# An early stick-breaking group in the first block's attention, and two Fourier input pairs inside the differential attention's loop

### What is the reference?

```python
def _mixing(h, w_in, ...):                      # first block, 256 tokens
    p = h @ w_in
    qa, ka, va, qi, ki, wi, qb, kb, vb, qc, kc, vc = jnp.split(p, _split_points(), axis=-1)
    ...                                         # norms and rotary embedding of a, i and c
    oa = _dsa(qa, ka, va, qi, ki, wi)           # 4 heads, keys chosen by an index (top 64)
    ob = _stick_breaking(qb, kb, vb)            # 4 heads
    oc = _swa_sinks(qc, kc, vc, sinks)          # 8 heads, 2 key heads, window 128
    o = _rms(jnp.concatenate([oa, ob, oc], axis=2), g_out)
    return o.reshape(B, L, MIX_WIDTH) @ w_o

# stick-breaking, one block of 128 queries
z = jnp.einsum('bqhd,bshd->bhqs', qn, k) * scale
log_keep = jnp.where(strict, jax.nn.log_sigmoid(-z), 0.0)
log_between = lax.cumsum(log_keep, axis=3, reverse=True) - log_keep
a = jnp.where(strict, jnp.exp(jax.nn.log_sigmoid(z) + log_between), 0.0)
ob = jnp.einsum('bhqs,bshd->bqhd', a, v)

# second block: 8 heads of differential attention, and a Fourier branch
w = p[:, :, 0] - lam * p[:, :, 1]               # p = softmax(q k), two maps per head
o_b = jnp.einsum('bhqk,bhkv->bhqv', w, v)
y_b = diffattn_out(o_b, subln_w, lam_init) * jax.nn.silu(bz)
y_c = fourier_mix(cu) * jax.nn.silu(cz)         # cu: 4 groups of 256 columns
```

### What was edited?

In the first block the columns of w_in are put in another order: ki and ka share the beginning, qb and kb stand before kc, and qc and qa come last. The scores of b are made between the projection's units (into the banks of the index scores), and its masks, logarithms, scans and first exponentials as well; two of the four top-k rounds that stood there move into the attention. The tiles of b are then the first that are turned and multiplied. The rotations and norms follow the new order.

In the second block the units of bz and cu form one run of 16 units. Two of the four cu pairs are made inside the loop, block of 128 tokens by block, in the bank that the gate units use; ScalarE copies each block out, and VectorE adds and subtracts two copies. After the loop there are two pairs where there were four, each followed by four head turns.

```diff
-KEY_I, VALUES, QUERY_C, QUERY_A = 2, 4, 10, 14
+KEY_I, VALUES, STICK, QUERY_C, QUERY_A = 2, 4, 8, 14, 18
-TILES = [("c0", 0), ("b", 0), ("c0", 1), ("b", 1), ("c1", 0), ("c1", 1), ("a", 0), ("a", 1)]
+TILES = [("b", 0), ("b", 1), ("c0", 0), ("c0", 1), ("c1", 0), ("c1", 1), ("a", 0), ("a", 1)]
...
+    def loop_work(l):
+        if l:
+            first_tile = {1: ("z", 1), 3: ("z", 2), 4: ("z", 3), 5: ("c", 0), 7: ("z", 4), 9: ("z", 5),
+                          10: ("c", 1), 12: ("z", 6), 14: ("z", 7)}
+        else:
+            first_tile = {1: ("z", 1), 4: ("z", 2), 7: ("z", 3), 10: ("c", 0), 14: ("z", 4), 17: ("z", 5),
+                          20: ("c", 1), 24: ("z", 6), 27: ("z", 7)}
+        out = {}
+        for f, (kind, x) in first_tile.items():
+            for part in range(len(unit_cuts(l)) if kind == "z" else per_head(l)):
+                out[f + part] = kind, x, part
+        return out
...
# TensorE, second block
+            def folded_block(y, part):
...
+                for k in range(KC):
+                    pe.matmul(out, H2[:, 0, k, cut], WH[:, both, k, :], start=(k == 0), stop=False)
+                    pe.matmul(out, H2[:, 0, k, cut], WL[:, both, k, :], start=False, stop=False)
+                    last = pe.matmul(out, H2[:, 1, k, cut], WH[:, both, k, :], start=False, stop=(k == KC - 1))
...
-                for x, part in pieces(f, l):
+                kind, x, part = loop_work(l).get(f, ("", 0, 0))
+                if kind == "z":
                     piece(x, *unit_cuts(l)[part])
+                if kind == "c":
+                    folded_block(x, part)
             value(len(steps) - 1)
-            for x in range(4):
-                token_pair(st["cu"], 0, 2 * x, H2, 2 * l, 4)
-                if x in (1, 2):
-                    for h in range(4 * x - 4, 4 * x):
-                        head_turn(h)
+            for x in range(2):
+                token_pair(st["bzcu"], 0, C_AT[C_IN_LOOP + x], H2, 2 * l, 4)
+                for h in range(4 * x, 4 * x + 4):
+                    head_turn(h)
...
# ScalarE and VectorE, second block's loop
+                act.activation(FOLDS[:, y, part, :], PS[:, 5, 0:T], ACT.Copy).then_inc(block_copied, 1)
...
+                ins = dve.tensor_tensor(V2[:, row, cut], FOLDS[:, y, part - 1, :], FOLDS[:, y, part, :], ALU.add)
...
+                ins = dve.tensor_tensor(V2[:, row + 1, cut], FOLDS[:, y, part - 1, :], FOLDS[:, y, part, :],
+                                        ALU.subtract)
...
# TensorE, first block: projection, then attention
+                if x in (12, 14):
+                    score(x // 2 - 6)
...
-            score(0)
-            score(1)
             modulate(next(steps))
+            query_sums((QUERY_A, QUERY_A + 1))
+            rotate(6)
             score(2)
-            score(3)
             pe.wait_ge(rot_read, 7 * (l + 1))
             pe.wait_ge(qs_read, l + 1)
-            for s in steps:
-                modulate(s)
             for i in range(8):
                 turn(i)
-                if i in (0, 2, 4, 5):
-                    score({0: 4, 2: 5, 4: 6, 5: 7}[i])
+                if i == 0:
+                    score(3)
+                    modulate(next(steps))
+                if 2 <= i < 6:
+                    score(i + 2)
...
# ScalarE, first block's projection
+                if x == 14:
+                    stick_logs(0)
+                if x == 15:
                     key_roots(1)
+                if x == 16:
+                    stick_logs(1)
+                if x == 17:
+                    stick_exps(0)
...
# VectorE, first block: projection, then attention
+                if x == 12:
+                    rope(2)
                 if x == 13:
+                    stick_begin(0)
+                if x in (12, 13):
+                    highest()
+                if x == 15:
+                    stick_begin(1)
+                    stick_sums(0)
+                if x == 16:
                     key_norm(1)
-                if x in (12, 14, 16, 18, 19):
-                    rope({12: 2, 14: 3, 16: 4, 18: 5, 19: 6}[x])
-                if x in (13, 15, 16, 17):
-                    highest()
+                    rope(3)
+                if x == 17:
+                    rope(4)
+                    stick_sums(1)
+                if x in (18, 19):
+                    rope(x - 13)
...
             begin("c0", 1)
-            stick_sums(0)
+            highest()
             extract(group)
+            end("c0", 0)
             highest()
-            stick_sums(1)
-            end("c0", 0)
             begin("c1", 0)
+            end("c0", 1)
             highest()
-            end("c0", 1)
             begin("c1", 1)
+            highest()
             highest()
             highest()
             select()
```

More of the change, by code:

```diff
@@ L46 @@
 IN_UNITS = V_UNITS + QK_UNITS
-KEY_I, VALUES, QUERY_C, QUERY_A = 2, 4, 10, 14
[L48 to L52, removed]
+KEY_I, VALUES, STICK, QUERY_C, QUERY_A = 2, 4, 8, 14, 18
+KEYS = (3, 12, 13)
+GAIN_OF = {3: 2, 12: 7, 13: 7, **{QUERY_C + i: 3 for i in range(4)}, QUERY_A: 0, QUERY_A + 1: 0}
+ROPES = ((0, 2), (2, 1), (3, 1), (10, 2), (8, 2), (12, 2), (14, 2))
+KEY_ROPES = {2: 1, 4: 2}
+ROTATED_AFTER = {2: 0, 5: 1, 12: 2, 16: 3, 17: 4, 18: 5, 19: 6}
+HEADS = {"c0": (10, 8, 1, 4, 0), "c1": (12, 9, 2, 6, 64), "a": (14, 3, 0, 0, 128), "b": (4, 6, 3, 2, 256)}
 SCORED = [(g, n) for g in ("b", "c0", "c1", "a") for n in range(2)]
 SOFT = SCORED[2:]
-TILES = [("c0", 0), ("b", 0), ("c0", 1), ("b", 1), ("c1", 0), ("c1", 1), ("a", 0), ("a", 1)]
+TILES = [("b", 0), ("b", 1), ("c0", 0), ("c0", 1), ("c1", 0), ("c1", 1), ("a", 0), ("a", 1)]
 PARITY = {"c0": 0, "b": 1, "c1": 0, "a": 1}
@@ L269, in build @@
     FOLD, SINES = work(17408, 4, T), work(18432, 4, 2, P)
+    FOLDS = work(17408, 2, 4, T)
     VP = work(19456, 2, 2 * T)
@@ new lines, in z_ended, with block_ended, block_count, inner_count @@
+    def z_ended(f, l):
+        kind, x, part = loop_work(l).get(f, ("", 0, 0))
+        return [x] if kind == "z" and part == len(unit_cuts(l)) - 1 else []
+    def block_ended(f, l):
+        kind, y, part = loop_work(l).get(f, ("", 0, 0))
+        return [(y, part)] if kind == "c" else []
+    def block_count(y, part, l):
+        return 8 * l + per_head(l) * y + part + 1
+    def inner_count(y, part, l):
+        return 6 * l + (per_head(l) - 1) * y + part + 1
+    def high_halves(f, l):
+        out = []
+        for at in range(f + 1):
+            after = f - at - 1 + l
+            for x in z_ended(at, l):
+                out += [(Z_AT[x], after)] if after in (0, 1) else []
+            for y, part in block_ended(at, l):
+                if part == per_head(l) - 1 and after in (0, 1):
+                    out += [(C_AT[y] + after, 0), (C_AT[y] + after, 1)]
+        return sorted(out)
@@ L468, in fourier_items, with low_halves @@
+    def low_halves(f, l):
+        out = []
+        for at in range(f + 1):
+            after = f - at - 2 + l
+            out += [Z_AT[x] for x in z_ended(at, l) if after == 0]
+            for y, part in block_ended(at, l):
+                if part == per_head(l) - 1 and after in (0, 1):
+                    out.append(C_AT[y] + after)
+        return sorted(out)
     def fourier_items(l):
-        return [(p, y) for p in parts(l) for y in range(4)], 8 * l, 8 + 16 * l
+        return [(p, y) for p in parts(l) for y in range(4)], 8 * l, 4 + 16 * l
@@ L747, in piece @@
                     last.then_inc(unit_done, 1)
+            def folded_block(y, part):
+                u, block = st["bzcu"] + C_AT[y], 2 * l + part
+                if part == 0:
+                    for half in range(2):
+                        pe.wait_ge(lo_done[half], u + 2)
+                    evicted(pe, u - 1)
+                else:
+                    pe.wait_ge(block_copied, block_count(y, part - 1, l))
+                out = PS[:, 5, 0:2 * P].rearrange("p (a c) -> p a c", a=2)
+                cut, both = slice(block * P, (block + 1) * P), slice(u % 4, u % 4 + 2)
+                for k in range(KC):
+                    pe.matmul(out, H2[:, 0, k, cut], WH[:, both, k, :], start=(k == 0), stop=False)
+                    pe.matmul(out, H2[:, 0, k, cut], WL[:, both, k, :], start=False, stop=False)
+                    last = pe.matmul(out, H2[:, 1, k, cut], WH[:, both, k, :], start=False, stop=(k == KC - 1))
+                if part == per_head(l) - 1:
+                    last.then_inc(unit_done, 2)
+                else:
+                    last.then_inc(block_done, 1)
             def head_turn(h):
@@ L1107, in z_unit, with block_copy @@
             def z_unit(x):
-                done(st["bz"], 0, x)
+                done(st["bzcu"], 0, Z_AT[x])
                 act.activation(SZ2[:, x, t0:], PS[:, 5, 0:n], ACT.Tanh, scale=0.5).then_inc(sig_done, 1)
+            def block_copy(y, part):
+                if part == per - 1:
+                    done(st["bzcu"], 0, C_AT[y] + 1)
+                else:
```

(122 more changed lines are left out.)

120 lines of the change are left out of this document (41 added, 79 removed).

### What does the profiler show before the change?

One profiled execution on the slowest core, in us unless ns is written; L12 is line 12 of the kernel. 1 busy time (PEld: TensorE's weight loads), 2 busy tenths in 40 slices (PEclk: granted clock), 3 DMA queues, 4 the chain that ended last, 5 costly groups with the idle time before them and its releaser, 6 DMA issues.

```text
span 2314.6 us, 41122 instructions
## 1 busy us (share of the span) xinstructions
PE 2220.9 (96%) x14780; PEld 1935.8 (84%) x14780; DVE 1304.0 (56%) x2274; ACT 1112.3 (48%) x2324; POOL 764.9 (33%) x563
## 2 busy tenths in 40 slices
PE   7989998989999899999999999999989999999998
PEld 4859997868999798878878679888879999787998
DVE  3668999666445725541253764364455564437663
ACT  3565554554555535532364653232343565647553
POOL 2405874513565221112222012222213235221443
PEclk9999999999999999999999999999999999999999
DMA  8766998667766331222222113222323335222554
GB/s 303 230 219 208 322 315 301 201 210 241 237 186 196 96 91 57 64 73 91 82 74 83 35 36 94 91 73 91 99 73 110 105 116 171 83 83 65 170 162 140
DMA packets 159781, 328.47 MB, mean 142 GB/s; under 512 B 17696, under 2 KB 21024, under 8 KB 159520
## 3 DMA queue, kind: packets, MB, share of 16 engines
q1 hardware_dynamic: 159504, 325.80, 43.8%
q0 software_dynamic: 144, 0.85, 0.1%
HBM read 325.53 MB, written 1.05 MB: 141 GB/s over the span
## 4 chain that ended last, share of the span: by engine, by line
PE 65%; issue 14%; DVE 9%; POOL 5%; DMA 2%; ACT 2%; SPq 1%; POOLq 0%; ACTq 0%; DVEq 0%
PE PS L1846 13%; PE PS L1847 13%; PE PS L1848 13%; PE PS L1891 4%; PE PS L1893 4%; PE PS L1892 4%; POOL WL L1763 4%; DVE WORK L2521 3%; DVE WL L2419 2%; PE PS L729 2%; PE PS L709 1%; DMA RAW<-stream 1%; POOL AR L1783 1%; PE PS L743 1%; DMA WORK<-mods 1%
## 5 line engine op out<-in xcount | busy, mean ns | idle before, releaser
L1763 POOL TENSOR_TENSOR WL<-RAW,WH 128x512 fp32r<-128x512 f32 x434 | 618.7, 1427 | 1447.9 <-ACT WH L2158 1298.0
L1846 PE MATMUL PS<-AR,WH 128*128 128x256 f32 (+1 forms) x2632 | 857.9, 326 | 3.4 <-DVE AR L1614 1.9
L1847 PE MATMUL PS<-AR,WH 128*128 128x256 f32 (+1 forms) x2632 | 844.1, 321 | 0.0
L1848 PE MATMUL PS<-AR,WL 128*128 128x256 f32 (+1 forms) x2632 | 844.0, 321 | 0.0
L2158 ACT ACTIVATE WH<-RAW 128x512 fp32r<-128x512 f32 x840 | 490.6, 626 | 302.5 <-PE PS L1848 190.6
L2419 DVE TENSOR_TENSOR WL<-RAW,WH 128x512 fp32r<-128x512 f32 x434 | 372.5, 858 | 448.9 <-ACT WH L2158 447.2
L1846 PEld LDWEIGHTS PS<-AR,WH 128*128 128x128 f32 x2632 | 496.8, 189 | 58.8 <-issue 12.1
L1847 PEld LDWEIGHTS PS<-AR,WH 128*128 128x128 f32 x2632 | 496.8, 189 | 41.4 <-issue 2.4
L1848 PEld LDWEIGHTS PS<-AR,WL 128*128 128x128 f32 x2632 | 496.5, 189 | 40.1
L1891 PE MATMUL PS<-WH,AR 128*128 128x256 f32 x768 | 219.2, 285 | 0.0
L1893 PE MATMUL PS<-WH,AR 128*128 128x256 f32 x768 | 216.3, 282 | 0.0
(11 more groups left out here) (310 smaller groups left out, 3103.0 us busy)
## 6 DMA issues: line engine op xcount, KB each, us to landing
RAW<-stream SPq DMA_DIRECT2D x868, 256.0 KB, 3.0
WORK<-mods SPq DMA_DIRECT2D x144, 512.0 KB, 5.8
WORK<-stream SPq DMA_DIRECT2D x68, 256.0 KB, 4.7
C<-consts SPq DMA_DIRECT2D x1, 1088.0 KB, 7.4
XX<-xT SPq DMA_DIRECT2D x1, 1024.0 KB, 9.8
XX<-ctxT SPq DMA_DIRECT2D x1, 1024.0 KB, 7.7
outT<-XX SPq DMA_DIRECT2D x1, 1024.0 KB, 4.8
C<-consts POOLq DMA_DIRECT2D x1, 832.0 KB, 7.0
```

What stands on the lines that cost most here:

```text
L1763: pool.tensor_tensor(WL[:, u % 4, cut, :], raw(u, 1), WH[:, u % 4, cut, :].bitcast(f32), ALU.subtract).then_inc(lo_done[1], 1)
L1846: pe.matmul(out, WH[:, u % 4, k, :], moving[:, 0, k, :], start=(k == 0), stop=False)
L1847: pe.matmul(out, WH[:, u % 4, k, :], moving[:, 1, k, :], start=False, stop=False)
L1848: last = pe.matmul(out, WL[:, u % 4, k, :], moving[:, 0, k, :], start=False, stop=(k == KC - 1))
```

### How fast was the old version?

| what | value |
|---|---|
| time, median of 3 runs (lowest, highest) | 2323.94 us (2315.23, 2323.98) |
| span of the profiled execution | 2314.6 us |
| TensorE busy | 2220.9 us, 96% |
| VectorE busy | 1304.0 us, 56% |
| ScalarE busy | 1112.3 us, 48% |
| GpSimd busy | 764.9 us, 33% |
| moved from memory | 325.53 MB, 141 GB/s over the span |

### Faster or slower?

The kernel now needs 0.51% more time.

The changed kernel takes 2330.26 us (median of 7 runs, 2329.5 to 2334.73); the kernel before takes 2320.62 us on the same chips (median of 7). The ratio is 1.0051, with a 95% interval of 1.0038 to 1.0064: slower by 0.5%. The two medians alone give 1.0042, which lies inside the interval. The spans of the two traces differ by 13.1 us (2327.7 less 2314.6) and not by the 9.6 us of the medians, because the profiled execution of before is one of its shortest.

The account below looks back on a forecast made before the run. TensorE was taken to bound the kernel, so only its idle or lower-clock time could be won: 9 us in the first block and 6 us in the loop, 15 us in all, giving 2309 us, range 2296 to 2324 us.

Parts of the forecast that it names:

- the first block's attention: First block: stick-breaking's work moved into the projection saves 4 to 5 us per layer, idle time and clock: 9 us.
- the second block's loop: Second block's loop: Fourier pairs fill steps without matrix work, winning about 4 us and 2 us, 6 us in all.
- lag in the projection: First block's projection: VectorE, busy 19.41 of 24.50 us, is nearly filled, so part of the lag comes back; unsized.
- strongest counter-case: VectorE, ScalarE late in projection; weights split late; TensorE loses 4 us per layer net, loop nothing: about 2332 us; slower 0.10.

### Why was the prediction wrong?

The forecast was 2309 us, 15 us faster: 9 from the first block's attention, 6 from the second block's loop. The kernel became 0.51% slower. Changed alone, the second block made it 0.12% faster (0.9988, 0.9976 to 0.9999), so the first block, forecast to gain, loses: some 0.6% or 15 us by the ratios, 11 by the medians. In the traces its lag when the second block's loop begins is 15.3 us (1270.13 against 1254.80). Part of that may be chance, because the kernel with the second block's change alone, whose first block is that of before, also came there 2.3 us later (1257.11).

**The cause.** In each layer of the first block TensorE now waits for VectorE at two places: 5.08 us in the projection, for a rotation, and 4.72 us in the attention, for the choice of keys (layer 0; layer 1 has 5.07 and 4.71). Behind each wait it runs at 1.2 GHz for some microseconds and not at 2.4: the granted clock is 0.71 and 0.66 of full speed in the two stretches around them. In layer 0 the last part of the projection grew by 9.0 us (39.90 to 48.94), and the attention won only 0.3 (51.48 to 51.21); in layer 1 it was 7.3 lost (40.19 to 47.51) and 0.9 won (51.79 to 50.91). Together that is 15.1 of the lag of 15.3 us.

**What the attention can win came out, and was spent.** The prediction said that stick-breaking's scores and scans, moved out of the attention, save 4 to 5 us per layer, with a lag in the projection already taken off. The first step that failed was to count what leaves VectorE's work in the attention and not what enters it. The change puts two more top-k rounds, 1.45 us each, ahead of the choice of keys, and the choice before ended only 0.4 us ahead of TensorE. Counted from the start of the attention in layer 0, TensorE now comes to the scores that need the keys after 19.9 us in place of 29.8, and the choice ends after 24.5 in place of 29.4: what TensorE saved was twice what VectorE saved. With the two rounds put back into the projection, the attention of layer 0 takes 46.9 us (123.00 to 169.87) where the kernel before takes 51.5, a gain of 4.6 us with nothing yet taken off for the projection; the rounds take 4.3 of it. Three kinds of run agree. Moved alone into the attention of the kernel before, the two rounds cost 7.9 us by the medians (1.0040), though only layer 0 of its trace shows the wait for them (2.48 us, and 0.28 in layer 1). Left out of the changed kernel, or put back into its projection at either of two places, they return 8 to 11 us by the ratios (1.0005, 1.0016 and 1.0012 in place of 1.0051), 5 to 7 by the medians.

**The lag in the projection was seen but undersized, and it is the larger loss.** The prediction read that VectorE was busy 19.41 of 24.50 us there, said that what moves in "nearly fills it", and gave "part of the lag" back, inside the 4 to 5 us. This is the second step that failed: the lag is 9.0 us in layer 0 and 7.3 in layer 1, against the 4.6 that the attention can win in a layer. In layer 0 the work that came into this stretch of TensorE (two sets of scores, 1.9 us) and the work that left it (the last sums and rotation, 2.0 us) cancel; the rest is the wait of 5.08, one of 0.95 and the half clock. On the average VectorE's work did nearly fit: the stretch before had 9.2 us of room (39.90 less 30.70), and 10.1 us came in (30.70 to 40.77). What counted was the stretch between the scores of b and the rotation, 8.9 us without a gap (100.97 to about 109.8), while TensorE needs 3.9 us for the unit between two rotations (101.70 to 105.57). Doing the norm and the rotation first and the scans later did not help (1.0058): the waiting was only divided between two rotations. With the rounds out of the attention, taking the scans' work out won 6.5 us but left 3.68 of the 5.08 us. Of the 3.9 us so taken out ahead of the wait 1.42 came back as a wait for ScalarE's weights, and 1.1 in a product of the keys' norm that started beside a GpSimd instruction. What of the remainder an earlier place for the scans, the keys' norm or ScalarE's logarithms would clear was not tried and stays open.

The prediction's strongest counter-case, VectorE and ScalarE behind in the projection, gave about 2332 us, and 2330 was measured. That nearness is luck. It had TensorE wait for weights split too late, and TensorE waits for a rotation whose bank VectorE has not read; it had 4 us per layer and no gain in the loop, and the layers lost 8.7 us (9.0 less 0.3) and 6.4 (7.3 less 0.9), while the second block won some 2.

**The loop was right in one layer only.** Forecast were 4 us in layer 0 and 2 in layer 1. In layer 0 loop and rest fall by 4.4 us, with TensorE's idle time in the loop going from 7.72 to 3.98 us: 11 of its 32 steps had no matrix work to hide behind, now 3. In layer 1 they grow by 3.4 us: idle time in the loop was only 3.22 us and is now 5.17, mostly at the ends, and the granted clock slips to 0.98 (0.84 in the loop's last 11 us, which had full clock before). With the first block left as before, the same two layers show the same 4.4 us won and 3.5 lost, so this is the loop's own. Which of its waits makes layer 1 worse was not isolated. The whole is some 2 us in place of 6.

What a wait costs besides itself shows at the rotation: two matmuls of 512 columns take 2.04 us behind the wait of 5.08, and 1.02 ahead of it. By the Trainium skill (TensorE: Matmul & The Clock Gate, the section on HAM oscillation) a wait for data can drop the clock, and the work behind it begins at the lower one; the trace agrees, though TensorE waits here for VectorE and not for a transfer.

### What carries over to other kernels?

When work moves ahead of a stage, list on the engine that gets it every waiting point of the main engine in both stages, with the slack that it has there: here 0.4 us at the choice of keys. Small pieces that make room (two top-k rounds) are part of the change's cost and land on whatever stands behind them. And look where the moved work stands, not only at the share of time that is free: the projection had nearly enough room for it and still lost 9.0 us in one layer and 7.3 in the other. A wait of a few microseconds on TensorE costs more than itself, by the half clock behind it: in layer 0 of the kernel before with only the two rounds moved, a wait of 2.48 us made the attention 6.2 us longer.

### What did the runs show of the hardware?

The first set's scans got longer by being moved. In the attention of the kernel before, four scans of 128 columns took 1.37 us and the subtraction behind them 0.69:

```profile
123.46 1.37 DVE L2678 TENSOR_TENSOR_SCAN WORK<-XX,WORK 128x128 f32<-128x128 f32 x4
124.87 0.69 DVE L2681 TENSOR_TENSOR WORK<-WORK 128x512 f32<-128x512 f32 x1
```

In the projection they take 2.27 and 1.60, 1.8 us more, on the path to the rotation. GpSimd works beside them there, by its timeline in the changed kernel:

```profile
102.17 1.50 POOL L1849 TENSOR_TENSOR WORK<-WORK,C 128x512 f32<-128x512 f32 x1
104.50 1.47 POOL L1856 TENSOR_TENSOR WL<-RAW,WH 128x512 fp32r<-128x512 f32 x1 [0.84 <-ACT WH L2251]
```

Each of the two longer steps of VectorE, the scans and the subtraction, starts (102.62 and 104.92) while one of these is running, and both have two inputs in SBUF. If each had stood still until GpSimd's instruction ended (103.67 and 105.97) and then taken its 1.37 and 0.69 us, they would end at 105.04 and 106.66; they end at 104.89 and 106.52. The second set's scans, in the same projection, start while GpSimd stands idle and did not get longer: 2.44 us, as in the attention before.

```profile
115.88 2.44 DVE L2753 TENSOR_TENSOR_SCAN WORK<-XX,WORK 128x256 f32<-128x256 f32 x4
```

The Trainium skill (SBUF — State Buffer, the section SBUF: two separate sides) says that a VectorE instruction with two inputs in SBUF and one of GpSimd that reads SBUF take a shared pair of ports as a lock, so that the later waits for the whole of the earlier. The trace agrees with that, though no run here took GpSimd's work away.
